# Two look-ahead steps of a chunked RWKV-7 scan, each moved to another level of the inversion

## The chip, the cores and the metric

The kernel runs on one core of a Trainium2 chip. The metric is device time in microseconds (us) of one launch. Before the change three runs gave 5979.69, 5987.94 and 5989.23 us, with the median 5987.94.

## The reference

One inference step of a two-layer backbone. Each layer has a mixer (windowed attention beside a bidirectional RWKV-7 recurrence, 8 heads of 64 each) and then a product-key retrieval over 16,384 experts. There are 640 tokens: 128 of context, 512 latent. The recurrence is run once forward and once backward:

```python
def _rwkv_step(S, inp):
    r, w, kk, a, k, v = inp
    sk = jnp.einsum('bdhvk,bdhk->bdhv', S, kk)
    S = S * w[..., None, :] - sk[..., :, None] * (kk * a)[..., None, :] + v[..., :, None] * k[..., None, :]
    return S, jnp.einsum('bdhvk,bdhk->bdhv', S, r)
...
    s_final, y = lax.scan(_rwkv_step, s0.astype(jnp.float32), xs)
```

Everything else (projections, attention, normalisation, experts) is computed by parts of the kernel that the change doesn't touch.

## The kernel before

The program is written by hand, engine by engine, with semaphores; no scheduler reorders it, so each engine executes its instructions in the order in which the loops below emit them. Two layers run one after the other. In each, the function `rwkv_scan` handles the recurrence: the 640 tokens are five tiles of 128, each of two chunks of 64, and two streams go side by side, stream 0 forward and stream 1 backward through the tiles. The whole loop over tiles is unrolled, so it stands in the program once and is executed for each of the two layers.

For each tile and stream the kernel

- exponentiates the running decay three times on ScalarE (`decays`, L981 to L989): `W_ex`, `W_inv` and `W_in`, 128x512 each. Each raises the semaphore `w_ready` by one;
- multiplies on VectorE (`ab`, L1053 to L1060): `aT` from `W_ex` (tile name rw_ar), a 128x8 copy `WC` of columns of `W_in`, and `bT` from `W_inv` (rw_bk). It waits for `w_ready` twice, the first time for `W_ex`, the second for all three;
- multiplies on GpSimd (`rk`, L1026 to L1035): `kT` from `W_inv` and, later, `rT` from `W_in`;
- forms pairwise products on TensorE (L1165 to L1180), and masks them on VectorE;
- inverts a triangular 64x64 matrix per head in six levels, `lv` 0 to 5 (L1224 to L1240). In a level TensorE makes for each stream 32 small matmuls `q` (into bank 0) and, except in level 5, 32 more `qt` (into bank 1), both from `UT` and `X`, for stream 0 first and then for stream 1. VectorE's `corner(st, i, lv)` (L1065) masks the `q` of level lv-1 into the `X` that level lv reads; ScalarE's `turned(st, i, lv)` (L1001) copies the `qt` of level lv-1 into the `UT` that level lv reads. In levels 0 to 2 TensorE also transposes `aT`, `bT` and `kT`, 8 matmuls per level (L1200), and ScalarE takes the results (`tokens`);
- after level 5 VectorE masks the last result (`cut(st.M, ...)`), and TensorE goes on with the products that give the state and the output of the tile.

`decays` and `ab` of tile 0 stand ahead of the loop. Those of the next tile, i+1, stand inside the levels of tile i, so that they are done when tile i+1 begins; the last of the five tiles has none. That makes four tiles per layer, eight in all, in which they stand inside. In the kernel before, ScalarE's loop at L1009 issues `decays` of stream 0 in its round for level 2 and of stream 1 in its round for level 3, and VectorE's loop at L1097 issues `ab` of stream 0 in its round for level 4, of stream 1 in its round for level 5.

Of the kernel before, what the change touches and what calls it, by code (L numbers as in the profile page):

```python
# [29 lines left out]
TILES = T // P  # L30
# [864 lines left out]
def rwkv_stream(nc, s, w, d):  # L895

    st = Stream()
    st.d = d
    st.tile = [m if d == 0 else TILES - 1 - m for m in range(TILES)]
    st.order = (0, 1) if d == 0 else (1, 0)  # L900
    st.kka, st.kk = s.z[:, 10 + 4 * d:14 + 4 * d, :], s.mix[:, 0:4, :]
    st.kmod = s.mix[:, 4:8, :] if d == 0 else s.x[:, 0:4, :]
    st.cum = w.cum[:, 4 * d:4 * d + 4]

    def channels(ap):
        return ap.rearrange("p (b t) -> p b t", t=P)

    def blocks(ap):
        return ap.rearrange("p (j t) -> p j t", t=CHUNK)

    def twins(ap):
        return ap.rearrange("p (j n t) -> p j n t", n=2, t=CHUNK)

    home = w.home[d]
    W = home["W"].rearrange("p (n b t) -> p n b t", n=3, t=P)
    st.W_in, st.W_inv, st.W_ex = W[:, 0], W[:, 1], W[:, 2]
    st.ar, st.bk = (home[n].rearrange("p (n b t) -> p n b t", n=2, t=P) for n in ("ar", "bk"))
    st.aT, st.rT, st.bT, st.kT = st.ar[:, 0], st.ar[:, 1], st.bk[:, 0], st.bk[:, 1]
    st.UT, st.X0, st.X1, st.PT, st.a_tok = (blocks(home[n]) for n in ("UT", "X0", "X1", "PT", "a_tok"))
    st.nf, st.kg, st.wf = (twins(home[n]) for n in ("nf", "kg", "wf"))  # L920
    st.X = (st.X0, st.X1)
    st.M, st.rr = st.X0, channels(home["X1"])
    st.A = home["UT"].rearrange("p (c b k) -> p c b k", c=2, k=CHUNK)
    st.state = [home["state"][:, 256 * n:256 * n + 256] for n in range(2)]
    st.init = home["init"]
    st.WC = home["WC"].rearrange("p (n c b) -> p n c b", n=2, c=2)
    st.ps = w.ps[:, 4 * d:4 * d + 4, :]

    def mask4(k):
        return bcast(bcast(w.masks[:, d, k, :], 1, RB), 1, 2)  # L930

    st.mask4 = mask4
    st.ident = bcast(w.ident2[:], 1, HEADS)
    return st


def token(st, i):

    return slice(st.tile[i] * P, st.tile[i] * P + P)


def rwkv_scan(nc, s, w, layer):
# [7 lines left out]
    streams = [rwkv_stream(nc, s, w, d) for d in range(2)]  # L950
    quads = ((0, 0), (1, 1), (0, 1), (1, 0))
    with stage(nc, *["r%d_%s" % (d, n) for d in range(2) for n in names]) as (block, *sems):
# [3 lines left out]
        @block.sync  # L956
        def _(sp):
            for st in streams:
                sp.dma_start(st.init, s.d["state_in"][bass.ds(layer * 2 + st.d, 1)]
                             .rearrange("a p n -> p (a n)")).then_inc(st.e["init_in"], 16)  # L960
            for st, i in ((streams[0], 0), (streams[1], TILES - 1)):
                sp.wait_ge(st.e["st_ready"], 2 * i + 2)
                sp.dma_start(s.d["state_out"][bass.ds(layer * 2 + st.d, 1)].rearrange("a p n -> p (a n)"),
                             st.state[0]).then_inc(st.e["out_done"], 16)
            for st in streams:
                sp.wait_ge(st.e["out_done"], 16)
# [9 lines left out]
        def pairs(ap):  # L976
            return ap.rearrange("p (h b) t -> p h b t", h=2)

        @block.scalar
        def _(act):  # L980
            def decays(st, i):  # L981
                e, c = st.e, st.tile[i] * 2
                if i:
                    act.wait_ge(e["ab_ready"], i)
                    act.wait_ge(e["rk_ready"], 2 * i)
                inner, outer = ((1, 0), (0, 1))[st.d]
                for dst, at, sign in ((st.W_ex, outer, -DECAY), (st.W_inv, inner, DECAY), (st.W_in, inner, -DECAY)):
                    nc.scalar.activation(dst.rearrange("p b (c t) -> p b c t", c=2), st.cum[:, :, c:c + 2, at:at + CHUNK],
                                         ACT.Exp, scale=sign).then_inc(e["w_ready"], 1)  # L989

            def tokens(st, i, n, dst, sign):
                act.wait_ge(st.e["tr_done"], 3 * i + n)
                nc.scalar.activation(pairs(dst), st.ps[:, 3, :].rearrange("p (b h k) -> p h b k", h=2, k=CHUNK), ACT.Copy,
                                     scale=sign).then_inc(st.e["tr_taken"], 1)

            def take_a(st, i):
                act.wait_ge(st.e["ar_done"], i + 1)
                nc.scalar.activation(st.A, st.ps[:, 2:4, :].rearrange("p c (b n k) -> p c b n k", n=2, k=CHUNK)[:, :, :, 0, :],
                                     ACT.Copy).then_inc(st.e["a_taken"], 1)

            def turned(st, i, lv):  # L1001
                act.wait_ge(st.e["qt_done"], (LEVELS - 1) * i + lv)
                nc.scalar.activation(st.UT, st.ps[:, 1, :].rearrange("p (j t) -> p j t", t=CHUNK),
                                     ACT.Copy).then_inc(st.e["ut_ready"], 1)

            for st in streams:
                decays(st, 0)
            for i in range(TILES):
                for lv in range(1, LEVELS):  # L1009
                    for st in streams:  # L1010
                        turned(st, i, lv)
                    if lv <= 3:
                        for st in streams:
                            tokens(st, i, lv, (st.a_tok, st.nf[:, :, 0, :], st.kg[:, :, 0, :])[lv - 1], (1.0, -1.0, 1.0)[lv - 1])
                    if lv in (2, 3) and i + 1 < TILES:
                        decays(streams[lv - 2], i + 1)
                for st in streams:
                    act.wait_ge(st.e["wf_done"], i + 1)
                    nc.scalar.activation(st.wf[:, 0:RB].rearrange("p b n t -> p (b n t)"), st.ps[:, 0, :],
                                         ACT.Copy).then_inc(st.e["w_low"], 1)  # L1020
                for st in streams:
                    take_a(st, i)
# [27 lines left out]
        def _(dve):  # L1050
            v = nc.vector

            def ab(st, i):  # L1053
                e = st.e
                dve.wait_ge(e["w_ready"], 3 * i + 1)
                v.tensor_tensor(st.aT, st.W_ex, st.kk[:, :, token(st, i)], ALU.mult)
                dve.wait_ge(e["w_ready"], 3 * i + 3)
                last = 63 if st.d == 0 else 0
                v.tensor_copy(st.WC[:, i % 2], st.W_in.rearrange("p b (c t) -> p c b t", c=2)[:, :, :, last])
                v.tensor_tensor(st.bT, st.W_inv, st.kka[:, :, token(st, i)], ALU.mult).then_inc(e["ab_ready"], 1)  # L1060
# [4 lines left out]
            def corner(st, i, lv):  # L1065
                dve.wait_ge(st.e["q_done"], LEVELS * i + lv)
                cut(st.X[lv % 2], one_bank(st, 0), st.mask4(5 + lv), st.e["x_ready"])
# [14 lines left out]
            for i in range(TILES):  # L1082
# [14 lines left out]
                for lv in range(1, LEVELS):  # L1097
                    for st in streams:
                        corner(st, i, lv)
                    if lv in (4, 5) and i + 1 < TILES:  # L1100
                        ab(streams[lv - 4], i + 1)
                for st in streams:
                    dve.wait_ge(st.e["q_done"], LEVELS * i + LEVELS)
                    cut(st.M, one_bank(st, 0), st.mask4(4), st.e["m_ready"])
# [1414 lines left out]
```

## Time and profile before

| | before |
|---|---|
| median of three runs | 5987.94 us |
| the profiled execution: its own time | 5987.94 us |
| the profiled execution: span from first to last instruction | 5986.1 us |
| mean granted TensorE clock | 0.955 |
| busy share: TensorE, VectorE, ScalarE, GpSimd | 92%, 54%, 37%, 36% |
| recurrence of layer 0, about | 522 to 790 us of the span |
| recurrence of layer 1, about | 3451 to 3720 us of the span |

A busy share says how much of the span an engine had something to execute, and not that this work was what the end waited for; and it is a mean over stages with different limits. The recurrence is two stretches of about 268 us out of 5986. The granted clock is a share of full speed: 1.00 is 2.4 GHz, 0.50 is 1.2 GHz. In a row of the timeline the first number is the start in us from the span's start, the second the time from start to end, and a bracket at the end of the row tells how long the engine had been idle before it and whose result it was that ended the idle time. Instructions of one form that follow one another are merged into one row, with their number behind the x. Since engines are pipelined, a row may start slightly before the end of the one before it.

### The profile page before, as it was taken

To read this page: it belongs to the slowest core of one execution; us is meant where nothing else is said; L and a number is where in the kernel's file an instruction comes from. 1 tells how busy PE (TensorE), PEld (TensorE's weight loads), DVE (VectorE), ACT (ScalarE), POOL (GpSimd) and SP (SyncE) were. 2 spreads that over 40 slices of the span, in tenths; PEclk is the share of its full clock that TensorE was granted. 3 is DMA by queue.
4 is the path that set the end of the run, shared out by engine and by line. 5 is a ranking of instruction groups with operands and counts; after the bars stand their busy time and mean duration, and the time that the engine had idled before them with its cause. 6 is when DMAs were issued, how large, how long until landed. Compare 5 with 4: busy or idle time off the path is not lost. (4 is left out here: it accounts for less than half of the span.)

```text
span 5986.1 us, 118166 instructions
## 1 busy us (share of the span) xinstructions
PE 5493.9 (92%) x47684; PEld 5304.9 (89%) x47684; DVE 3256.8 (54%) x6040; ACT 2190.6 (37%) x2677; POOL 2133.0 (36%) x968
## 2 busy tenths in 40 slices
PE   5877988899999999999979688789999999999999
PEld 2766878899999999999968488789999999999998
DVE  4545547656555145665645455495565531566665
ACT  4433222355555522222224332124555564222221
POOL 0001112466556543343300012125566564334332
PEclk8888999999999999999989799899999999999999
DMA  5200012355555565445411001124555556544543
GB/s 202 82 33 14 4 59 85 108 167 180 177 177 178 179 209 175 163 164 178 140 68 55 15 11 39 69 73 140 177 176 181 176 169 223 178 161 164 176 162 111
DMA packets 303981, 777.46 MB, mean 130 GB/s; under 512 B 23724, under 2 KB 109228, under 8 KB 299496
## 3 DMA queue, kind: packets, MB, share of 16 engines
q1 hardware_dynamic: 303592, 771.94, 38.1%
q8 instruction: 285, 4.67, 0.3%
q14 instruction: 104, 0.85, 0.0%
HBM read 586.52 MB, written 185.34 MB: 129 GB/s over the span
## 5 line engine op out<-in xcount | busy, mean ns | idle before, releaser
L2112 POOL TENSOR_TENSOR ex_v_lo<-ex_v_raw,ex_v_hi 128x1024 fp32r<-128x1024 f32 x256 | 692.8, 2727 | 1070.9 <-ACT ex_v_hi L2018 1070.9
L335 PE MATMUL ex_ps<-tk_h_hi,tk_u_hi 128*128 128x320 f32 x4096 | 965.5, 317 | 43.0 <-POOL tk_u_lo L2100 34.6
L2100 POOL TENSOR_TENSOR tk_u_lo<-tk_u_raw,tk_u_hi 128x1024 fp32r<-128x1024 f32 x256 | 640.2, 2501 | 876.5 <-ACT tk_u_hi L1988 863.6
L335 PE MATMUL ex_ps<-ex_wa_hi,ex_v_hi 128*128 128x320 f32 x4096 | 935.0, 310 | 18.8 <-issue 18.8
L335 PE MATMUL ex_ps<-tk_h_hi,tk_u_lo 128*128 128x320 f32 x4096 | 937.2, 310 | 0.0
L335 PE MATMUL ex_ps<-tk_h_lo,tk_u_hi 128*128 128x320 f32 x4096 | 936.3, 310 | 0.0
L335 PE MATMUL ex_ps<-ex_wa_lo,ex_v_hi 128*128 128x320 f32 x4096 | 935.1, 309 | 0.0
L335 PE MATMUL ex_ps<-ex_wa_hi,ex_v_lo 128*128 128x320 f32 x4096 | 934.7, 309 | 0.0
L2272 DVE TENSOR_TENSOR ex_y<-ex_y,ex_ps 128x640 f32<-128x640 f32 x496 | 406.2, 819 | 670.1 <-PE ex_ps L335 665.9
L335 PEld LDWEIGHTS ex_ps<-tk_h_hi,tk_u_hi 128*128 128x128 f32 x4096 | 679.3, 190 | 45.0 <-POOL tk_u_lo L2100 35.5
L335 PEld LDWEIGHTS ex_ps<-ex_wa_hi,ex_v_hi 128*128 128x128 f32 x4096 | 686.4, 188 | 19.3 <-issue 19.3
L335 PEld LDWEIGHTS ex_ps<-tk_h_lo,tk_u_hi 128*128 128x128 f32 x4096 | 688.9, 189 | 0.0
L335 PEld LDWEIGHTS ex_ps<-tk_h_hi,tk_u_lo 128*128 128x128 f32 x4096 | 687.7, 189 | 0.0
L335 PEld LDWEIGHTS ex_ps<-ex_wa_hi,ex_v_lo 128*128 128x128 f32 x4096 | 686.6, 188 | 0.0
L335 PEld LDWEIGHTS ex_ps<-ex_wa_lo,ex_v_hi 128*128 128x128 f32 x4096 | 686.3, 188 | 0.0
L2231 DVE CUSTOM_DVE_ANT_0 ex_ps<-x,tk_silu 128x512 f32<-128x512 f32 x384 | 348.5, 908 | 607.2 <-DMA x<-in_w_mod_rows 595.1
L2107 POOL TENSOR_TENSOR x<-tk_one_hot,tk_g_hk 128x512 f32<-128x512 bf16 x320 | 576.5, 1807 | 77.0 <-PE ex_ps L1921 72.9
L2012 ACT ACTIVATE tk_grid<-ex_ps 128x512 f32<-128x512 f32 x320 | 357.0, 1115 | 477.7 <-PE ex_ps L1921 477.7
L2018 ACT ACTIVATE ex_v_hi<-ex_v_raw 128x1024 fp32r<-128x1024 f32 x256 | 268.4, 1048 | 693.4 <-PE ex_ps L335 693.4
L2023 ACT ACTIVATE ex_wa_hi<-x 128x640 fp32r<-128x640 f32 x256 | 189.2, 739 | 620.6 <-DVE x L2257 620.6
L2005 ACT ACTIVATE x<-tk_one_hot 128x512 f32<-128x512 bf16 x320 | 391.0, 1222 | 7.9 <-DVE tk_one_hot L2304 7.9
L2263 DVE TENSOR_TENSOR ex_wa_lo<-x,ex_wa_hi 128x640 fp32r<-128x640 f32 x256 | 375.2, 1466 | 30.5 <-ACT ex_wa_hi L2023 21.3
(321 smaller groups left out, 7961.2 us busy)
## 6 DMA issues: line engine op xcount, KB each, us to landing
tk_u_raw<-in_expert_u SPq DMA_DIRECT2D x256, 512.0 KB, 4.3
ex_v_raw<-in_expert_v SPq DMA_DIRECT2D x256, 512.0 KB, 3.3
act_spill<-tk_act_e SPq DMA_DIRECT2D x256, 320.0 KB, 2.3
grid_scratch<-tk_grid SPq DMA_DIRECT2D x160, 512.0 KB, 5.6
ex_g<-grid_scratch SPq DMA_DIRECT2D x64, 1280.0 KB, 10.5
x<-in_w_mod_rows SPq DMA_DIRECT2D x192, 256.0 KB, 4.7
ex_a<-act_spill SPq DMA_DIRECT2D x32, 1280.0 KB, 7.0
x<-act_spill SPq DMA_DIRECT2D x32, 1280.0 KB, 6.9
```

Source lines behind the costliest of these rows:

```text
L335: ins = nc.tensor.matmul(out[:, q, 0:HALF], a, b[:, q * HALF:(q + 1) * HALF], start=(first and n == 0), stop=(last and n == 2))
L2005: nc.scalar.activation(on_j[:, n % S], tokens_of(n // B % 2, 1, n % B), ACT.Copy).then_inc(e["onj"], 1)
L2012: nc.scalar.activation(grid[:, half, :, at * B:(at + 1) * B].rearrange("p i t -> p t i"), ps_g[:, n % S], ACT.Copy).then_inc(e["taken"], 1)
L2018: nc.scalar.activation(v_hi[h][:, k], v_raw[:, k], ACT.Copy).then_inc(e["v_hi"], 1)
L2023: nc.scalar.activation(wa_hi[h][:, k], wa[:, k % 2], ACT.Copy).then_inc(e["wa_hi"], 1)
L2100: nc.gpsimd.tensor_tensor(u_lo[:, at % 2], u_raw[:, at % 3], u_hi[:, at % 2].bitcast(F32), ALU.subtract).then_inc(e["u_split"], 1)
L2107: nc.gpsimd.tensor_tensor(on_i[:, n % S], tokens_of(n // B % 2, 0, n % B), bcast(g_hk[:, at], 2, P), ALU.mult).then_inc(e["oni"], 1)
L2112: nc.gpsimd.tensor_tensor(v_lo[h][:, k], v_raw[:, k], v_hi[h][:, k].bitcast(F32), ALU.subtract).then_inc(e["v_split"], 1)
L2231: last = v.tensor_tensor_reduce(ps_m, w_mod[:, n % 2], silu[:, k, n % 2 * 512:n % 2 * 512 + 512], 1.0, 0.0, ALU.mult, ALU.add, tile_sums[: ...
L2263: v.tensor_tensor(wa_lo[h][:, k], wa[:, k % 2], wa_hi[h][:, k].bitcast(F32), ALU.subtract).then_inc(e["wa_split"], 1)
L2272: v.tensor_tensor(yb, yb, new, ALU.add).then_inc(e["y_added"], 1)
```

## The change

ScalarE's `decays` for the next tile are issued in the rounds for levels 4 and 5 rather than 2 and 3, and VectorE's `ab` for the next tile in the rounds for levels 3 and 4 rather than 4 and 5. The `elif` belongs to `if lv <= 3`, so it takes levels 4 and 5. No instruction is added, removed or resized.

```diff
@@ -1012,8 +1012,8 @@
                     if lv <= 3:
                         for st in streams:
                             tokens(st, i, lv, (st.a_tok, st.nf[:, :, 0, :], st.kg[:, :, 0, :])[lv - 1], (1.0, -1.0, 1.0)[lv - 1])
-                    if lv in (2, 3) and i + 1 < TILES:
-                        decays(streams[lv - 2], i + 1)
+                    elif i + 1 < TILES:
+                        decays(streams[lv - 4], i + 1)
@@ -1097,8 +1097,8 @@
                 for lv in range(1, LEVELS):
                     for st in streams:
                         corner(st, i, lv)
-                    if lv in (4, 5) and i + 1 < TILES:
-                        ab(streams[lv - 4], i + 1)
+                    if lv in (3, 4) and i + 1 < TILES:
+                        ab(streams[lv - 3], i + 1)
```

ScalarE, tile 0, from the first `decays` inside the levels before the change. `rw_UT0` and `rw_UT1` at L1003 are `turned` of stream 0 and 1 (here of levels 3, 4 and 5), `rw_kg` at L993 is `tokens`, and `rw_W0` and `rw_W1` at L988 are `decays` of stream 0 and 1. Before:

```order
L988 ACTIVATE rw_W0<-cum 128x512 x3
L1003 ACTIVATE rw_UT0<-rw_ps 128x512
L1003 ACTIVATE rw_UT1<-rw_ps 128x512
L993 ACTIVATE rw_kg0<-rw_ps 128x8x64
L993 ACTIVATE rw_kg1<-rw_ps 128x8x64
L988 ACTIVATE rw_W1<-cum 128x512 x3
L1003 ACTIVATE rw_UT0<-rw_ps 128x512
L1003 ACTIVATE rw_UT1<-rw_ps 128x512
L1003 ACTIVATE rw_UT0<-rw_ps 128x512
L1003 ACTIVATE rw_UT1<-rw_ps 128x512
```

The same place on ScalarE after the change:

```order
L1003 ACTIVATE rw_UT0<-rw_ps 128x512
L1003 ACTIVATE rw_UT1<-rw_ps 128x512
L993 ACTIVATE rw_kg0<-rw_ps 128x8x64
L993 ACTIVATE rw_kg1<-rw_ps 128x8x64
L1003 ACTIVATE rw_UT0<-rw_ps 128x512
L1003 ACTIVATE rw_UT1<-rw_ps 128x512
L988 ACTIVATE rw_W0<-cum 128x512 x3
L1003 ACTIVATE rw_UT0<-rw_ps 128x512
L1003 ACTIVATE rw_UT1<-rw_ps 128x512
L988 ACTIVATE rw_W1<-cum 128x512 x3
```

The exponentials of stream 0 have moved behind both `turned` of level 4, those of stream 1 behind both `turned` of level 5.

VectorE, tile 0, the difference. `rw_X` at L1063 is `corner`, with its last digit for the stream; the ones marked `-` at the top and `+` in the middle are of level 4, those marked `-` in the middle and `+` at the end of level 5; L1056, L1059 and L1060 are `ab`, first of stream 0 and then of stream 1:

```order
-L1063 TENSOR_TENSOR rw_X00<-rw_ps,rw_masks 128x512
-L1063 TENSOR_TENSOR rw_X01<-rw_ps,rw_masks 128x512
 L1056 TENSOR_TENSOR rw_ar0<-rw_W0,mix 128x512
 L1059 COPY rw_WC0<-rw_W0 128x8
 L1060 TENSOR_TENSOR rw_bk0<-rw_W0,z 128x512
-L1063 TENSOR_TENSOR rw_X10<-rw_ps,rw_masks 128x512
-L1063 TENSOR_TENSOR rw_X11<-rw_ps,rw_masks 128x512
+L1063 TENSOR_TENSOR rw_X00<-rw_ps,rw_masks 128x512
+L1063 TENSOR_TENSOR rw_X01<-rw_ps,rw_masks 128x512
 L1056 TENSOR_TENSOR rw_ar1<-rw_W1,mix 128x512
 L1059 COPY rw_WC1<-rw_W1 128x8
 L1060 TENSOR_TENSOR rw_bk1<-rw_W1,z 128x512
```

`ab` of stream 0 has moved ahead of both `corner` of level 4, and `ab` of stream 1 ahead of both `corner` of level 5. The same shift stands in each of the four tiles that have a next one.

## Rows read from the trace of the kernel before

**Rows 1.** The page, busy time, share of the span and instructions of each engine.

```profile
PE 5493.9 (92%) x47684; PEld 5304.9 (89%) x47684; DVE 3256.8 (54%) x6040; ACT 2190.6 (37%) x2677; POOL 2133.0 (36%) x968
```

**Rows 2.** Busy time per stretch, with granted clock, DMA share and GB/s last.

```profile
522.00:790.00 268.00, 234.95 (x6840) 226.76 (x6840) 141.31 (x232) 72.65 (x130) 42.83 (x30) 0.92 0.02 6
```

**Rows 3.** Timeline of TensorE, tile 0, layer 0: from level 3 to 5.

```profile
559.51 1.10 PE L1188 MATMUL rw_ps<-rw_UT,rw_X 64*64 64x64 f32 x32
560.44 1.10 PE L1188 MATMUL rw_ps<-rw_X,rw_UT 64*64 64x64 f32 x32
...
562.31 1.10 PE L1188 MATMUL rw_ps<-rw_X,rw_UT 64*64 64x64 f32 x32
563.24 1.10 PE L1188 MATMUL rw_ps<-rw_UT,rw_X 64*64 64x64 f32 x32
564.17 2.10 PE L1188 MATMUL rw_ps<-rw_X,rw_UT 64*64 64x64 f32 x64
```

**Rows 4.** Timeline of VectorE, the same levels.

```profile
561.60 0.69 DVE L1063 TENSOR_TENSOR rw_X<-rw_ps,rw_masks 128x512 f32<-128x512 f32 x1
563.46 0.69 DVE L1063 TENSOR_TENSOR rw_X<-rw_ps,rw_masks 128x512 f32<-128x512 f32 x1 [1.17 <-PE rw_ps L1188]
...
564.66 0.17 DVE L1059 COPY rw_WC<-rw_W 128x8 f32<-128x8 f32 x1
564.74 0.69 DVE L1060 TENSOR_TENSOR rw_bk<-rw_W,z 128x512 f32<-128x512 f32 x1
565.34 0.68 DVE L1063 TENSOR_TENSOR rw_X<-rw_ps,rw_masks 128x512 f32<-128x512 f32 x1
```

**Rows 5.** Timeline of ScalarE, the same tile.

```profile
555.75 0.60 ACT L1003 ACTIVATE rw_UT<-rw_ps 128x512 f32<-128x512 f32 x1 [1.19 <-PE rw_ps L1188]
556.33 1.09 ACT L993 ACTIVATE rw_kg<-rw_ps 128x512 f32<-128x512 f32 x2
...
560.65 0.60 ACT L1003 ACTIVATE rw_UT<-rw_ps 128x512 f32<-128x512 f32 x1 [1.19 <-PE rw_ps L1188]
```

**Rows 6.** Timeline of GpSimd, tile 0: `rT` of the next tile.

```profile
577.04 2.51 POOL L1035 TENSOR_TENSOR rw_ar<-rw_W,rk 128x512 f32<-128x512 f32 x2 [17.24 <-DVE rw_X L1114]
```

**Rows 7.** Timeline of all engines where the recurrence of layer 0 begins.

```profile
524.19 3.25 ACT L988 ACTIVATE rw_W<-cum 128x512 f32<-128x512 f32 x6 [8.01 <-PEq L73]
...
525.42 1.27 POOL L1035 TENSOR_TENSOR rw_bk<-rw_W,mix 128x512 f32<-128x512 f32 x1 [133.89 <-ACT rw_W L988]
525.90 0.81 DVE L1059 COPY rw_WC<-rw_W 128x8 f32<-128x8 f32 x1 [0.36 <-ACT rw_W L988]
526.63 0.68 DVE L1060 TENSOR_TENSOR rw_bk<-rw_W,z 128x512 f32<-128x512 f32 x1
...
527.24 1.76 DVE L1056 TENSOR_TENSOR rw_ar<-rw_W,mix 128x512 f32<-128x512 f32 x1
...
527.37 1.99 PE L1177 MATMUL rw_ps<-rw_bk,rw_ar 64*64 64x128 f32 x32 [9.98 <-DVE rw_bk L1060]
```

**Rows 8.** Timeline of TensorE: tile 1 of layer 0, then tile 4 of layer 1.

```profile
589.24 0.69 PE L1169 MATMUL rw_ps<-rw_ar,rw_bk 64*64 64x64 f32 x32 [3.54 <-DVE rk L1063]
...
590.95 1.87 PE L1188 MATMUL rw_ps<-rw_X,rw_UT 64*64 64x64 f32 x32
...
596.33 1.09 PE L1200 MATMUL rw_ps<-ident,rw_ar 128*128 128x128 f32 x8
597.35 1.15 PE L1188 MATMUL rw_ps<-rw_X,rw_UT 64*64 64x64 f32 x32
...
601.23 1.09 PE L1200 MATMUL rw_ps<-ident,rw_bk 128*128 128x128 f32 x8
...
3670.95 2.33 PE L1169 MATMUL rw_ps<-rw_ar,rw_bk 64*64 64x64 f32 x64 [3.53 <-DVE rk L1063]
...
3678.52 1.09 PE L1200 MATMUL rw_ps<-ident,rw_ar 128*128 128x128 f32 x8
```

**Rows 9.** Busy time in a stretch of level 0 of tile 1, layer 0.

```profile
590.95:594.35 3.40, 3.40 (x79) 3.40 (x72) 1.41 (x3) 0.00 (x0) 0.00 (x0) 0.51 0.03 5
```

## The prediction, written before the changed kernel was run

> **What bounds the kernel now.** I read the page's busy shares first: TensorE has work for 92% of the span [rows 1]. The change sits in the recurrence alone, so the next view is the busy time of that stretch: 234.95 of 268 us on TensorE, 141 on VectorE, 73 on ScalarE, 43 on GpSimd, at a mean clock of 0.92 [rows 2]; layer 1 has the same shape. Then the timeline of one tile, engine by engine, which is where this case is decided. In levels 3 to 5 TensorE starts the 32 matmuls of one product 0.93 us after those of the one before (559.51 to 560.44, 563.24 to 564.17), and no row has an idle bracket [rows 3]: these levels are bound by TensorE. VectorE and ScalarE do wait there, for TensorE: `corner` of stream 1 starts after 1.17 us of idleness, `turned` after 1.19 [rows 4, 5]. So before the change both have slack of about a microsecond per product, and TensorE has none. A term counts only if it makes TensorE wait, or if it takes away one of TensorE's own waits.
>
> **What the moves take away: nothing.** VectorE's `ab` of stream 1 loses its place ahead of the cut of the last result (565.34), and `ab` of stream 0 its place ahead of a `corner` (561.60). Did they delay these? The `corner` that waits plainly for TensorE starts 1.15 us after its product (562.31 to 563.46). The two that follow `ab` start 1.16 us (560.44 to 561.60) and 1.17 us (564.17 to 565.34) after theirs [rows 3, 4]. So `ab` fits its gaps to within 0.02 us, and moving it earlier earns at most 8 x 0.03, or 0.2 us. ScalarE's exponentials leave the rounds of levels 2 and 3, where TensorE had no idle time either. I take 0 for both. Having `aT` and `bT` earlier does not start the next tile earlier, because that start also needs `rT`, which GpSimd computes only once the current tile has given up its space: it sits idle for 17.24 us before that [rows 6].
>
> **What the moves add: two waits in a ring, in each of eight tiles.** VectorE executes in order. After the change it comes from `corner` of level 3 to `ab` of stream 0, which waits for the exponentials; behind it are queued both `corner` of level 4, for which TensorE's level 4 waits. ScalarE issues those exponentials only after `turned` of stream 1 for level 4, which waits for the last product of TensorE's level 3. So TensorE finishes level 3, and only then a serial chain begins. It isn't a deadlock, since everything that level 3 needs stands ahead of the wait. From the start of TensorE's last product of level 3:
>
> - to `turned` of stream 1: 559.51 to 560.65, 1.14 us [rows 3, 5];
> - to the next ScalarE instruction: 555.75 to 556.33, 0.58 us [rows 5];
> - from the first exponential to the instruction behind `ab`. This very sequence stands at the start of the layer, where VectorE also waits for it: ScalarE 524.19, `WC` copy 525.90, `bT` 526.63, the next VectorE instruction 527.24, so 3.05 us [rows 7];
> - `corner` of stream 0: 0.69 us [rows 4];
> - from the end of a VectorE instruction to the matmul that waits for it: 526.63 + 0.68 = 527.31 to 527.37, 0.06 us [rows 7].
>
> The sum is 5.52 us, and today the same step takes 0.93 [rows 3]. TensorE starts level 4 later by 4.59 us. `corner` of stream 1 follows 0.6 us behind that of stream 0 and is ready before its product's turn.
>
> The same ring closes once more: `ab` of stream 1 stands ahead of both `corner` of level 5 and waits for exponentials that stand behind `turned` of stream 1 for level 5. Another 4.59 us. After that nothing is owed. Two stalls in each of four tiles of two layers are 16 stalls, 16 x 4.59 = 73.4 us.
>
> In the layer's start the 128x8 copy takes 0.81 us, while in the middle of a tile it takes 0.17. GpSimd's `kT` ran from 525.42 to 526.69, and the copy ended at 526.71: it was held until GpSimd was through [rows 4, 7]. After the change GpSimd starts `kT` on the same exponential and the copy meets it again, so I keep the slower form. If it doesn't, `bT` follows the copy by 0.08 (564.66 to 564.74) and not by 0.73 us; each stall is then 0.65 shorter, 3.94 us, and the sum is 63.0. No VectorE row suggests anything below that.
>
> **The clock.** TensorE stands still for some 4.5 us, 16 times. The nearest rows are the tile starts, where it waits 3.54 us on VectorE's masks. In the work that follows, the granted clock is 0.51, the lower level of 1.2 GHz [rows 9]. What that costs: at full clock the stretch from the first matmuls behind that wait to level 0's transposes would be 1.71 us (589.24 to 590.95, still at full clock) plus one level with transposes ahead of it, 3.88 us (597.35 to 601.23), together 5.59. It takes 7.09 in the first of the eight tile starts (589.24 to 596.33) and 7.57 in the last (3670.95 to 3678.52) [rows 8]: 1.50 and 1.98 us lost. The mean over all eight is 1.90 lost. Bounds for one new stall: 0, if the clock stays up, and 3.73, if all of the following level (560.44 to 564.17, 3.73 us) runs at half speed. I take 1.90, the row it is nearest to: a wait of similar length, followed by the same small matmuls. 16 x 1.90 = 30.4 us.
>
> The Trainium skill (TensorE: Matmul & The Clock Gate, section "What's actually happening") advises not to model the warm-up closely, as it is under 1% of a typical span. By it the term of 30.4 us, 0.5% of this span, would be left out, and the forecast would be that of the second case below. The same page's section "HAM oscillation" says that a wait inside a repeated loop is charged anew in each turn. This trace agrees with the second: all eight tile starts show the loss.
>
> **Sum.** 73.4 + 30.4 = 103.8 us, onto the profiled execution's 5987.94 (span 5986.1 plus 1.8 around it), which is also the median of the runs. That gives 6091.7, say 6092 us, slower by 1.7%. It is over half as much again as the recurrence's whole idle time on TensorE in one layer (268 less 234.95, 33 us, so 66 in both).
>
> **Rivals.**
>
> - *The clock stays up.* 5988 + 73 = 6061. For it: a stall alone doesn't decide when the level changes, and busy stretches surround these. Against: eight of eight waits of 3.54 us are followed by the loss. Chance 0.11.
> - *The clock stays down longer.* Two stalls 9 us apart may keep level 4 wholly at the lower level, with part of what follows level 5. 16 x 3.73 = 59.7, so 6121. For it: within a tile the second stall comes soon after the first. Against: no tile start loses much over 2 us. Chance 0.12.
> - *Only one ring closes per tile*, because the second `ab` finds something ready: 5988 + 52 = 6040. The order of instructions speaks against it, since both rings are built alike. Chance 0.04.
> - *Not slower: the wait costs nothing.* Its place is `ab` of stream 0 behind `corner` of level 3; its price is that `ab` simply runs there, in an idle stretch. The time would be 5988, within 0.2 us. It would need the exponentials to be in memory before TensorE asks for level 4, at 560.44. It decides from that point: each microsecond later than about 558 (560.44 less 2 for `bT`, `corner` and the hand-over) shows on TensorE. ScalarE's order puts them behind an instruction that starts at 560.65 [rows 5], so only if that order didn't hold. Chance 0.03.
>
> **How the numbers follow.** The forecast has 0.70. Its own range goes from 5988 + 63.0 + 24 (1.50 per stall) = 6075 to 5988 + 73.4 + 45 (2.8 per stall, halfway to the bound) = 6106. For 8 in 10 I go down to 6060, which takes in the case with the clock up, and up to 6116, which takes in most of the longer low clock. Differences under 0.2% (12 us) are about what a measurement of this kernel can't tell from none. Faster has 0.01 (nothing in the trace would pay for it), within 0.2% has 0.02, slower has 0.97.
>
> **What the profile after would show.** TensorE's timeline should have two new idle brackets in each of tiles 0 to 3, on the first product of level 4 and on that of level 5, of about 4.4 us (4.59 less what a product runs on beyond its 0.93), released by VectorE's L1063; none in tile 4. VectorE should have waits for ScalarE's L988, about 6 us in level 3. The `WC` copy shows which form holds, 0.8 or 0.17 us. The recurrence grows from 268 to about 320 us per layer and its mean clock falls below 0.92; expert stages stay as long as they were. I am wrong if the brackets are absent or much shorter than 3.9 us, if they come once per tile, or if the levels behind them lose nothing to the clock.

## The result: 1.7% slower, and the profile after

| | before | after |
|---|---|---|
| median | 5985.7 us (4 runs, the three and one of 5983.47) | 6087.59 us (4 runs, 6083.84 to 6093.95) |
| ratio | | 1.0172 (95% interval 1.0154 to 1.0190) |
| span of the profiled execution | 5986.1 us | 6082.5 us |
| recurrence, first to last start of a TensorE row, layer 0 and layer 1 | 257.8 and 257.4 us | 306.4 and 309.0 us |
| mean granted clock | 0.955 | 0.951 |

The two recurrences grew by 48.6 and 51.6 us, together 100.2; everything else in the profiled execution shrank by 3.8 us, which is as much as two executions differ. So the whole loss lies where the change was made. On TensorE, levels 3 to 5 of tile 0 now read (start, length, instruction, and in brackets the idle time with its releaser; these rows answer to [rows 3]):

```profile
556.88 1.10 PE L1188 MATMUL rw_ps<-rw_UT,rw_X 64*64 64x64 f32 x32
562.28 1.97 PE L1188 MATMUL rw_ps<-rw_X,rw_UT 64*64 64x64 f32 x32 [4.30 <-DVE rw_X L1063]
564.05 1.92 PE L1188 MATMUL rw_ps<-rw_UT,rw_X 64*64 64x64 f32 x32
565.75 1.92 PE L1188 MATMUL rw_ps<-rw_X,rw_UT 64*64 64x64 f32 x32
567.46 1.25 PE L1188 MATMUL rw_ps<-rw_UT,rw_X 64*64 64x64 f32 x32
573.02 3.68 PE L1188 MATMUL rw_ps<-rw_X,rw_UT 64*64 64x64 f32 x64 [4.31 <-DVE rw_X L1063]
...
587.48 0.69 PE L1261 MATMUL rw_ps<-z,rw_kg 64*64 64x64 f32 x32 [0.86 <-DVE rw_kg L1111]
```

There was no bracket here before; now there are two, and both name VectorE's `corner`. From the last product of level 3 to the first of level 4 it takes 562.28 - 556.88 = 5.40 us where it took 0.93. The products behind the bracket are longer too, 1.92 instead of 1.10 us each, until the clock comes back during the fourth of them. VectorE and ScalarE in the same place (timelines of the two engines; VectorE's answer to [rows 4], ScalarE's to [rows 5]):

```profile
552.20 0.69 DVE L1063 TENSOR_TENSOR rw_X<-rw_ps,rw_masks 128x512 f32<-128x512 f32 x1 [1.18 <-PE rw_ps L1188]
559.18 0.69 DVE L1056 TENSOR_TENSOR rw_ar<-rw_W,mix 128x512 f32<-128x512 f32 x1 [6.29 <-ACT rw_W L988]
560.22 0.81 DVE L1059 COPY rw_WC<-rw_W 128x8 f32<-128x8 f32 x1 [0.35 <-ACT rw_W L988]
560.95 0.68 DVE L1060 TENSOR_TENSOR rw_bk<-rw_W,z 128x512 f32<-128x512 f32 x1
561.55 1.27 DVE L1063 TENSOR_TENSOR rw_X<-rw_ps,rw_masks 128x512 f32<-128x512 f32 x2
...
558.03 0.60 ACT L1003 ACTIVATE rw_UT<-rw_ps 128x512 f32<-128x512 f32 x1 [1.27 <-PE rw_ps L1188]
558.52 1.66 ACT L988 ACTIVATE rw_W<-cum 128x512 f32<-128x512 f32 x3
```

Read from the bottom: `turned` of stream 1 waits for TensorE, the exponentials stand behind it, VectorE has been idle for 6.29 us waiting for the first of them, and `corner` of level 4 (561.55), which TensorE needs, stands behind `ab`. The clock by stretch (length, busy times of TensorE matmul, TensorE load, VectorE, ScalarE and GpSimd, then granted clock, DMA share and GB/s) is at the lower of its two levels, 1.2 GHz, in the work behind both waits, and over the whole recurrence it is 0.89 and 0.88:

```profile
562.28:567.00 4.72, 4.71 (x88) 4.72 (x90) 0.55 (x1) 0.60 (x1) 0.00 (x0) 0.50 0.00 0
573.02:576.49 3.47, 3.47 (x65) 3.47 (x66) 1.23 (x2) 0.00 (x0) 0.00 (x0) 0.50 0.00 0
524.00:834.00 310.00, 247.97 (x6840) 239.02 (x6840) 144.79 (x229) 71.16 (x126) 41.64 (x30) 0.89 0.01 3
3501.00:3813.00 312.00, 250.83 (x6840) 241.62 (x6840) 144.16 (x228) 70.74 (x125) 41.44 (x29) 0.88 0.01 3
```

### The profile page after: what moved, and what is told of

Same layout as the page of the kernel before. It is cut to its first block and busy times, and to the rows that moved or that the text cites. A ratio compares the mean times of both kernels' runs of the same rounds, so it can differ in the third digit from the quotient of the medians.

```text
span 6082.5 us, 118166 instructions
## 1 busy us (share of the span) xinstructions
PE 5516.9 (91%) x47684; PEld 5328.2 (88%) x47684; DVE 3273.7 (54%) x6040; ACT 2191.9 (36%) x2677; POOL 2127.9 (35%) x968
```

## The experiments

All times are compared with runs of the kernel before on the same chip: 5988.67 us (median) for the first four experiments, 5987.03 for the next three, 5988.99 for the last. "More" or "less than before" is the difference from these; for the changed kernel it is 101.9 us (6087.59 less 5985.7).

**1. VectorE's edit alone.**

```diff
 (kernel before)
-                    if lv in (4, 5) and i + 1 < TILES:
-                        ab(streams[lv - 4], i + 1)
+                    if lv in (3, 4) and i + 1 < TILES:
+                        ab(streams[lv - 3], i + 1)
```

> Only VectorE's edit is made: ab goes to the rounds for levels 3 and 4, and the exponentials stay in the rounds for levels 2 and 3. Ring theory (the loss comes from ab standing behind exponentials that stand behind the level it blocks): the exponentials of stream 0 are done before corner of level 3 ends, so nothing waits, and the time is that of before, 5986 us within 6. Rival, position theory (ab ahead of the corners of levels 4 and 5 is itself what costs, since 1.3 us of VectorE work now stands ahead of what TensorE waits for): each of 16 places costs up to 1.3 us, and the time is 5995 to 6007.

Measured 5988.64 us, ratio 1.0000 (0.9990 to 1.0009). The position of `ab` costs nothing by itself. VectorE at `ab` of stream 1, now between the corners of levels 4 and 5 (562.62 is `corner` of level 4, stream 1):

```profile
562.62 0.69 DVE L1063 TENSOR_TENSOR rw_X<-rw_ps,rw_masks 128x512 f32<-128x512 f32 x1 [1.17 <-PE rw_ps L1188]
563.23 0.68 DVE L1056 TENSOR_TENSOR rw_ar<-rw_W,mix 128x512 f32<-128x512 f32 x1
563.83 0.17 DVE L1059 COPY rw_WC<-rw_W 128x8 f32<-128x8 f32 x1
```

`ab` starts without a bracket and fits where VectorE would otherwise wait for TensorE. The position theory falls.

**2. ScalarE's edit alone.**

```diff
 (kernel before)
-                    if lv in (2, 3) and i + 1 < TILES:
-                        decays(streams[lv - 2], i + 1)
+                    elif i + 1 < TILES:
+                        decays(streams[lv - 4], i + 1)
```

> Only ScalarE's edit is made: the exponentials go to the rounds for levels 4 and 5, and ab stays in the rounds for levels 4 and 5. Ring theory: ab of stream 0 now blocks the corners of level 5 rather than those of level 4, while TensorE still has level 4 to do. Worked out on the times of tile 0 of before: turned of stream 1 starts at 560.65, the exponentials at 561.14, corner of level 5 at 564.17 and not 561.60, so TensorE's level 5 begins 0.7 us late; then ab of stream 1 ahead of the last cut delays it from 565.34 to 567.91, so 2.6 us per tile in all, 8 x 2.6 = 21 us, and since no idle time is longer than 2 us the clock costs little: 6007 us (6002 to 6018). Rival, lateness theory (the later exponentials alone are the cause, wherever ab stands): about the whole loss, 6088.

Measured 6008.79 us, ratio 1.0032 (1.0018 to 1.0045): 20.1 us more, and 21 had been worked out. One edit costs 20, the other nothing, both together 102. The loss is in their combination, and neither order is bad alone: here `ab` also waits for late exponentials, but one round further on, when TensorE has a level left to work on. TensorE's longest new wait is now 1.65 us, ahead of the product behind the last level:

```profile
572.70 3.60 PE L1194 MATMUL rw_ps<-rk,rw_X 64*64 64x128 f32 x62 [1.65 <-DVE rw_X L1063]
```

**3. Both edits for stream 0 only.**

```diff
 (kernel before)
-                    if lv in (2, 3) and i + 1 < TILES:
-                        decays(streams[lv - 2], i + 1)
+                    if lv in (3, 4) and i + 1 < TILES:
+                        decays(streams[4 - lv], i + 1)
...
-                    if lv in (4, 5) and i + 1 < TILES:
-                        ab(streams[lv - 4], i + 1)
+                    if lv in (3, 5) and i + 1 < TILES:
+                        ab(streams[(lv - 3) // 2], i + 1)
```

> Both edits are made for stream 0 alone (exponentials in the round for level 4, ab in that for level 3); stream 1 keeps its places of before. Ring theory: one stall per tile, ahead of level 4, and none ahead of level 5; half of the loss of 102 us, so 6037 us (6030 to 6043), and one idle bracket of 4.3 us in each of eight tiles. Rival: a stall of one stream is partly covered by work of the other, and only both together lose much: under 6025.

Measured 6039.84 us, ratio 1.0088 (1.0072 to 1.0103): 51.2 us more, half of 101.9. Each of the eight tiles has one bracket of 4.30 or 4.31 us, in tile 0 this one:

```profile
565.12 1.97 PE L1188 MATMUL rw_ps<-rw_X,rw_UT 64*64 64x64 f32 x32 [4.30 <-DVE rw_X L1063]
```

The two rings of a tile add up, and the work of the other stream covers neither.

**4. The same lateness without the ring.**

```diff
 (changed kernel)
                 for lv in range(1, LEVELS):
+                    if lv > 3 and i + 1 < TILES:
+                        decays(streams[lv - 4], i + 1)
                     for st in streams:
                         turned(st, i, lv)
...
-                    elif i + 1 < TILES:
-                        decays(streams[lv - 4], i + 1)
```

> The changed kernel, except that in the rounds for levels 4 and 5 the exponentials are issued ahead of the two turned instead of behind them. They are still two rounds later than before and ab still stands in rounds 3 and 4. Ring theory: the exponentials no longer wait for the level that ab blocks. Stream 0: exponentials at 557.30, corner of level 4 at 560.33 and TensorE at 561.07, 0.6 us late; stream 1: 0.1 us late. 8 x 0.75 = 6 us, and no idle time long enough for the clock to fall: 5992 us (5986 to 6000). Rival, lateness theory: lateness by two rounds is what costs, and the time stays at 6070 to 6090.

Measured 5994.93 us, ratio 1.0012 (1.0002 to 1.0021): 6.3 us more than before, and 95.6 of the 102 us are gone, although the exponentials still stand in the rounds for levels 4 and 5. They only come ahead of the two `turned` of their round rather than behind. TensorE's level 4 starts after a short wait and at full clock:

```profile
561.36 1.10 PE L1188 MATMUL rw_ps<-rw_UT,rw_X 64*64 64x64 f32 x32
562.93 1.15 PE L1188 MATMUL rw_ps<-rw_X,rw_UT 64*64 64x64 f32 x32 [0.47 <-DVE rw_X L1063]
```

So the cause is not how late the exponentials are in the program, but that they stand behind an instruction which waits for the last product of level 3, so that `ab` and `corner`, which TensorE needs for level 4, can only begin when TensorE has nothing left to do. The lateness theory falls.

**5. TensorE kept busy in the waits.**

```diff
 (changed kernel, inside TensorE's loop over the levels; FILL = 30)
+                    if lv in (3, 4) and i + 1 < TILES:
+                        pe.wait_ge(streams[0].e["tr_taken"], 3 * i + 3)
+                        for n in range(FILL):
+                            tr(streams[0].ps[:, 3, (n % 4) * P:(n % 4 + 1) * P], s.ident[:], s.ident[:])
```

> The changed kernel, with 30 transposes of the identity (128x128) put on TensorE behind the last product of level 3 and again behind that of level 4, in the four tiles that have a next one; their result, in a bank that is free there, is used by nothing. By the trace of before 8 such transposes take 1.03 us, so 30 take 3.85 us, which is less than the idle 4.3 us: level 4 and 5 can start no later for them. Clock theory: the waits of 4.47 us stay, 16 x 4.47 = 71.5 us, but the granted clock stays at 1.00 behind them, and the clock's share of the loss goes away: 5986 + 72 = 6057 us (6050 to 6063). Rival: the rest of the loss (102 less 72, 30 us) isn't the clock but something else in the chain (later hand-overs, tile starts): the time stays at 6088, or rises.

Measured 6059.26 us, ratio 1.0121 (1.0106 to 1.0137): 72.2 us more than before, where 71.5 had been worked out for the waits alone. That it comes so close is partly luck: the tile starts got some 4 us cheaper here too, as in the changed kernel (see "What the sum lacked" below), and the two recurrences together grew by 69.8 us in the trace. TensorE with its 30 transposes in the first wait, then the clock over both waits of tile 0:

```profile
558.99 3.50 PE L1245 MATMUL rw_ps<-ident 128*128 128x128 f32 x30
563.37 1.15 PE L1189 MATMUL rw_ps<-rw_X,rw_UT 64*64 64x64 f32 x32 [0.89 <-DVE rw_X L1064]
...
560.00:580.00 20.00, 18.22 (x387) 17.68 (x389) 9.44 (x15) 5.81 (x11) 2.55 (x2) 1.00 0.01 2
```

Level 4 still starts 5.41 us after the last product of level 3 (557.96 to 563.37), as in the changed kernel, so the wait is untouched; but the clock stays at 1.00, and the first product takes 1.15 instead of 1.97 us. The 30 us that go away (101.9 less 72.2) are the clock's. Adding 480 useless matmuls makes this kernel faster by some 30 us.

**6. GpSimd's `kT` out of the way.**

```diff
 (changed kernel)
                 pool.wait_ge(e["w_ready"], 3 * i + (2, 3)[n])
+                if n == 0:
+                    pool.wait_ge(e["ab_ready"], i + 1)
```

> The changed kernel, with GpSimd's kT of the next tile made to wait until ab of its stream is done, so that it doesn't run beside the small VectorE copy of 128x8. Theory: the copy takes 0.81 us because GpSimd's multiplication holds it; without that it takes 0.17, each of the 16 stalls is 0.65 us shorter, and the time is 10 us less than that of the changed kernel: 6078 us (6073 to 6084). Rival: the copy is slow because it comes straight behind a wait for ScalarE, whatever GpSimd does: 0.81 us stays and the time is 6088.

Measured 6070.21 us, ratio 1.0138 (1.0123 to 1.0154): 83.2 us more than before, so 18.7 less than the change. VectorE in the first wait, and TensorE behind it:

```profile
563.29 0.17 DVE L1061 COPY rw_WC<-rw_W 128x8 f32<-128x8 f32 x1 [0.35 <-ACT rw_W L988]
563.37 0.69 DVE L1062 TENSOR_TENSOR rw_bk<-rw_W,z 128x512 f32<-128x512 f32 x1
563.97 1.28 DVE L1065 TENSOR_TENSOR rw_X<-rw_ps,rw_masks 128x512 f32<-128x512 f32 x2
564.19 1.27 POOL L1037 TENSOR_TENSOR rw_bk<-rw_W,mix 128x512 f32<-128x512 f32 x1 [25.13 <-DVE rw_bk L1062]
...
564.71 1.97 PE L1190 MATMUL rw_ps<-rw_X,rw_UT 64*64 64x64 f32 x32 [3.66 <-DVE rw_X L1065]
```

The mechanism is as expected: the copy takes 0.17 and not 0.81 us, and every wait is 3.66 or 3.67 instead of 4.30 or 4.31. That was sized at 16 x 0.64 = 10.2 us, though, and 18.7 came. The medians alone can't tell these two apart, as each of the two times is known only to some 10 us either way; but in the traces the two recurrences, from the first exponential to the last matmul, are 17.8 us shorter. The trace names two things that I had left out. A shorter wait also leaves less work at the lower clock: the loss behind a wait, measured as in the section on the prediction below, falls from 2.06 to 1.57 us, 16 x 0.49 = 8 us. And the new wait acts in the first tile of each layer too, where it takes 0.9 and 1.0 us off the start (from the first exponential to the first product at L1169, here L1171, 13.76 and 13.72 instead of 14.70 us), 1.9 in all.

That it is GpSimd that holds the copy shows in the changed kernel too. There `kT` ended at 561.01, and the copy (560.22, 0.81 us, shown above) at 561.03:

```profile
559.75 1.26 POOL L1035 TENSOR_TENSOR rw_bk<-rw_W,mix 128x512 f32<-128x512 f32 x1 [23.52 <-ACT rw_W L988]
```

The two corners (563.97) run beside `kT` (564.19) at their usual pace. The Trainium skill (GPSIMD Engine Reference, section "1. Specifications") says that GpSimd and VectorE share their SBUF interfaces and that VectorE instructions in a two-port mode or with two SBUF inputs contend. The trace agrees for two inputs: the corner, which has only its mask in SBUF, was not held, and in the kernel before a VectorE multiplication with two inputs in SBUF took 1.76 instead of 0.69 us (527.24, [rows 7]) beside this one of GpSimd:

```profile
527.00 1.45 POOL L1035 TENSOR_TENSOR rw_bk<-rw_W,x 128x512 f32<-128x512 f32 x1 [0.30 <-ACT rw_W L988]
```

The copy has one input, and it was held all the same; whether it ran in a two-port mode no run here shows.

**7. Another order at the tile start, on the kernel before.**

```diff
 (kernel before; VectorE)
                     v.tensor_tensor(st.X0, st.X0, st.ident, ALU.add).then_inc(e["x_ready"], 1)
-                for st in streams:
                     cut(st.PT, by_head(st, 0, 1), st.mask4(3), st.e["p_taken"])
                     cut(st.nf[:, :, 1, :], by_head(st, 2, 1), st.mask4(1), st.e["f_taken"])
 (TensorE: the third pair product moves into level 0)
-                for st in streams:
-                    pe.wait_ge(st.e["f_taken"], i + 1)
-                    pe.wait_ge(st.e["ut_cut"], i + 1)
-                    pair_product(st, 2, st.kT, st.rT).then_inc(st.e["kr_done"], 1)
...
+                        if lv == 0:
+                            pe.wait_ge(e["f_taken"], i + 1)
+                            pe.wait_ge(e["ut_cut"], i + 1)
+                            pair_product(st, 2, st.kT, st.rT).then_inc(e["kr_done"], 1)
```

> The kernel before (both moves undone), with another order at the start of each of the ten tiles: VectorE makes both further masks of stream 0 right behind its first three instructions and then those of stream 1, and TensorE begins level 0 of stream 0 before the third pair product of stream 1. The rule learnt: what TensorE is idle for is what stands ahead of the releasing instruction on VectorE; today that is 3.54 us behind eight masks. Theory: TensorE's first wait ends 1.8 us earlier (behind five masks), stream 0's products of level 0 (1.86 us) fill the wait for stream 1, so 1.8 us per tile, plus the clock's 1.9 where the shorter idle time no longer brings it down: 10 x 1.8 = 18 to 37 us, the time 5949 to 5968, most likely 5960. Rival: stream 1's masks end no earlier than before, and what level 1 waits for follows them, so that the time only moves from one wait to the next: 5986.

Measured 5952.62 us, ratio 0.9943 (0.9929 to 0.9956): 34.4 us less than before. TensorE at the start of tile 1 (these rows answer to [rows 8]), and the clock of layer 0's recurrence:

```profile
588.00 0.69 PE L1168 MATMUL rw_ps<-rw_ar,rw_bk 64*64 64x64 f32 x32 [1.74 <-DVE rk L1063]
...
588.51 1.10 PE L1187 MATMUL rw_ps<-rw_X,rw_UT 64*64 64x64 f32 x32
589.45 1.10 PE L1187 MATMUL rw_ps<-rw_UT,rw_X 64*64 64x64 f32 x32
...
590.99 0.69 PE L1168 MATMUL rw_ps<-rw_ar,rw_bk 64*64 64x64 f32 x32 [0.44 <-DVE rk L1063]
...
531.00:773.00 242.00, 224.36 (x6840) 216.33 (x6840) 137.21 (x228) 69.68 (x125) 41.37 (x29) 0.98 0.02 4
```

The wait is 1.74 instead of 3.54 us, stream 0's two products of level 0 fill the wait for stream 1, and the clock no longer falls at the tile starts: from the first matmul to level 0's transposes it takes 5.48 us, which is at full clock, and not 7.09 to 7.72. Both parts of the expectation show in all ten tile starts: 1.8 us less of the first wait each, and 18.9 us less in sum in the stretches behind it (54.7 and not 73.6). This order beats both kernels.

**8. Experiments 5 and 6 together** (with FILL = 24).

> Both of the two last edits together: GpSimd's kT waits for ab, and 24 transposes of the identity (3.1 us) stand on TensorE in each of the 16 waits, which are 3.66 us of idleness there. The later kT alone had brought 18 us where the shorter wait accounts for 16 x 0.64 = 10.2. Theory: the other 8 us are the clock's, because a shorter wait leaves less work at the lower clock. Then with the clock kept up the later kT is worth only the 10 us: 6059 less 10, 6049 us (6043 to 6053). Rival: the later kT saves something else on the way (GpSimd's or VectorE's memory traffic), and then the two gains add up in full: 6059 less 18, 6041 us.

Measured 6044.62 us, ratio 1.0095 (1.0080 to 1.0109): 55.6 us more than before. Compared with experiment 5 that is 16.6 us less by the medians and 13.5 by the spans. The bet was 10 against 18, and it lies between them; the intervals, some 9 us either way on each of the two times, can't decide it. From the first exponential to the last matmul the two recurrences together are 14.0 us shorter than in experiment 5. Of these, 10.2 are the shorter waits and 1.9 the layer starts, which the expectation still left out. About 2 us have no name, and the split of experiment 6's gain between waits and clock is shown by its trace but not confirmed by this run.

## Why the prediction came out right, point by point

Forecast 6092 us, range 6060 to 6116, measured 6087.6.

- *Nothing is taken away.* Holds. Experiment 1 measures 0.0 us (within 0.1%) for the earlier `ab`.
- *Two rings in each of eight tiles.* Holds. There are 16 brackets of 4.30 or 4.31 us (about 4.4 was forecast), none in tile 4. Experiment 3 shows that they add up, and experiment 4 what causes them.
- *Size of a ring.* Forecast 4.59 us late, measured 5.40 - 0.93 = 4.47, so 71.5 and not 73.4 us. The link that was mis-sized is the one from `turned` to the next ScalarE instruction: taken as 0.58 from a neighbour [rows 5], it is 0.49 (558.03 to 558.52). The three exponentials with `ab` took 3.03 us, against 3.05 [rows 7].
- *The copy is held by GpSimd.* Holds. It takes 0.81 us here, and 0.17 once `kT` is out of the way.
- *The clock.* Forecast 1.90 us behind each wait, 30.4 in all. At full clock it would be 8.20 us from the first product of level 4 to that of level 5 (2.80 of products, then the 5.40), and 12.18 from there to the product that waits 0.86 us (564.17 to 576.35 before). In tile 0 these take 10.74 and 14.46 (573.02 to 587.48), so 2.54 and 2.28 are lost. Over eight tiles the first loses 1.27 to 2.81 us and the second 1.51 to 2.43, on average 2.11 and 2.01, or 2.06 a wait and 33.0 in all. In experiment 5, with the clock up, the same two stretches take 8.26 to 8.28 and 12.21 or 12.22 us, in sum 32.1 less than after the change, and the whole time is 29.7 less; so the cause is shown and not only argued. The largest loss behind a wait, 2.81 us, is well under the 3.73 us of the rival in which the clock stays down longer. The rival with the clock up would have given 6061. The Trainium skill (TensorE: Matmul & The Clock Gate, section "What's actually happening") calls the warm-up under 1% of a typical span and advises against fitting it closely. The trace agrees with the share, as 33.0 us are 0.5% of this span, but they are a third of this change's effect.
- *What the sum lacked.* The tile starts got cheaper: the ten stretches from the first matmul to the transposes [rows 8] are 69.7 us in sum and were 73.6 before. I had them unchanged. Why they got cheaper stays open; in experiment 5, where the clock had stayed up behind the new waits, they are 69.7 as well, so the low clock there isn't the reason. So 71.5 + 33.0 - 3.9 = 100.6, and the recurrences grew by 100.2. A forecast of 103.8 met a measured 101.9 because two terms erred upward (73.4 and the missing -3.9) and one downward (30.4); that it came within 2 us is partly luck.

## What to carry to other kernels

When a step is moved on an engine that executes in order, don't ask how late it will be, but behind which wait it will stand, and whether that wait ends only when the engine that needs the step has no other work left. If so, the engines take turns instead of overlapping, and the full latency of the chain shows, here in 16 places of 16. Experiments 1 and 2 cost 0 and 20 us and their combination 102, so test edits to a producer and its consumer together as well as apart. And a wait of a few microseconds on TensorE should be charged with the clock behind it, here 1.3 to 2.8 us on top of 4.5; shortening such a wait and filling it with useful products, as experiment 7 did at the tile starts, wins both.

## What the runs showed of the hardware

A GpSimd multiplication of 128x512 holds back a VectorE copy of only 128x8 until it is through (0.81 instead of 0.17 us), and taking it out of the way was worth 18.7 us by the medians and 17.8 in the traces of the recurrences, nearly twice the waits that it shortened. I hadn't expected that useless work could pay so plainly: 30 transposes in each wait made the changed kernel some 30 us faster, only through the granted clock. Nor that the loss behind a wait would differ as much between tiles that execute the same instructions: 9.47 us in one tile and 11.01 in another for the stretch from level 4 to level 5.
